# Even layer: the norm of the delta rule's output moved into the block of the out projection, with the attention's four slices split inside it

## The chip, the cores and the metric

The kernel runs on one core of one Trainium2 chip. The metric is the device time of one execution in microseconds (us), the median of several runs. TensorE is called PE in the profile, its weight loads PEld, VectorE DVE, ScalarE ACT, GpSimd POOL and the engine that issues DMAs SP. All arithmetic that matters here is float32; a product is made exact enough by splitting both factors into a rounded high part and a remainder (the low part) and adding three products.

## The reference, cut to what matters

The program is a two-layer encoder. The change lies in the first (even) layer, after its delta rule and its attention:

```python
o_a = rms_norm(o_a, out_norm) * silu(z_a)          # delta rule: 4 heads of 128 channels, 1024 tokens
o_b = sliding_window_attention(...) * silu(z_b)     # 8 heads of 64 channels
mixed = concat([o_a, o_b], axis=-1)                 # 1024 tokens x 1024 channels
h = x + mixed @ w_out                               # w_out: 1024 x 1024
```

`rms_norm` here divides each head's 128 channels by the root of their mean square plus 1e-6, token by token, and multiplies by a gain per channel.

## The kernel before, in words

Activations lie channel-major: 128 channels on the partitions, 1024 tokens along the row. So `mixed` is eight slices of 128x1024: four of the delta rule (`v`, in area `A_F[2]`) and four of the attention (`zb`, in `A_F[6]`, already multiplied by their gate). The program is a chain of blocks, and at the end of each all engines meet at a barrier. Inside a block each engine runs its own list in order. Where several programs share a block (`side_by_side`), each is a generator that yields a number, its pace, ahead of each piece, and `in_turn` gives every engine the piece with the smallest number next: these numbers alone fix the order, and an engine whose next instruction waits lets nothing behind it pass.

Three blocks matter. **The attention's block** runs `swa_attend` beside `gdn_state`, the delta rule. **The norm's block**, `norm_blocks` with tag "eo" (lines 621 to 714): ACT squares the four slices of `v` (L664); PE adds the squares over the partitions into one row for each head, spread over four groups of 32 rows (L684); ACT takes the root (L666, with a table load ahead of it), DVE the reciprocal (L703); ACT and DVE split the result into `rows_hi` (L669) and `rows_lo` (L707); PE spreads each head's row to 128 partitions, a low and a high product for each half of 512 tokens (L695, L696); DVE multiplies slice, gain and spread row (L713). Beside it POOL multiplies `v` by its gate (L675) and SP loads the first three 128-row pieces of `w_out` (L649). **The out projection's block**, `project_out` with tag "eout" (L1477): for each slice k ACT makes the high part of the slice (`mh`, L1533) and of the weight piece (`wh`, held in `xt_hi`, L1535), POOL the low part of the slice (`ml`, L1550), DVE that of the weight piece (`wl`, held in `xt_lo`, L1581). PE then forms the three products (`three_passes`, L167 to L169; so one product of 128x512 is one matmul) for token tiles 0 to 3, two halves each, in the eight PSUM banks: 24 matmuls for each slice. When all eight slices are in, DVE adds the residual to each tile (L1586), and PE goes through tiles 4 to 7, all slices for each: 384 matmuls in all. SP reloads the three weight buffers as `wl` frees them (L1514). The attention's scores are L1397, its last gating L1426. `project_out` is also used by the odd layer, with four slices early and four after a signal (`early`, `ready`).

Of the kernel before, what the change touches and what calls it, by code (L numbers as in the profile page):

```python
# [12 lines left out]
F32 = mybir.dt.float32  # L13
F32R = mybir.dt.float32r
I32 = mybir.dt.int32
ALU = mybir.AluOpType
ACT = mybir.ActivationFunctionType
AX = mybir.AxisListType.X

D, T, P = 1024, 1024, 128  # L20
KT = D // P
NT = T // P
W = D // 2
# [1291 lines left out]
    return kd, vw, bias, bias0  # L1315


def swa_attend(co, sinks, zb):

# [154 lines left out]
    return dict(sync=sync, gpsimd=gpsimd, tensor=tensor, vector=vector, scalar=scalar)  # L1474


def project_out(co, tag, w, mixed, hi_at, lo_at, res, dst, stored, fetched=False, fetch=(), early=KT, ready=None, keep=None):  # L1477

# [9 lines left out]
    wr = [co.at(A_F[4] + 1024 * i, (D,)) for i in range(3)]  # L1488
    rr = [co.at(A_T + 1024 * i, (D,)) for i in range(3)]
    loaded = fetched or [co.sem(f"{tag}_w{i}") for i in range(3)]  # L1490
# [4 lines left out]
    base = 20 if early < KT else 0  # L1495
# [5 lines left out]
    def sync(sp):  # L1501
        yield 0
        for k in range(3):
            if not fetched:
                sp.dma_start(wr[k], w[k * P:(k + 1) * P, :]).then_inc(loaded[k], 16)
            if k < len(fetch):
                sp.dma_start(*fetch[k]).then_inc(mixed_in[k], 16)
        for k in range(3, len(fetch)):
            sp.dma_start(*fetch[k]).then_inc(mixed_in[k], 16)
        for k in range(3):  # L1510
            sp.dma_start(rr[k], res[k * P:(k + 1) * P, :]).then_inc(resin[k], 16)
        for k in range(3, KT):
            sp.wait_ge(low_w, k - 2)
            sp.dma_start(wr[k % 3], w[k * P:(k + 1) * P, :]).then_inc(loaded[k % 3], 16)  # L1514
        for t in range(NT):
            sp.wait_ge(added, t + 1)
            sp.dma_start(dst[t * P:(t + 1) * P, :], to[t]).then_inc(stored[t % 3], 16)
            if t + 3 < NT:
                if not keep:
                    sp.wait_ge(stored[t % 3], 16 * (t // 3 + 1))  # L1520
                sp.dma_start(rr[t % 3], res[(t + 3) * P:(t + 4) * P, :]).then_inc(resin[t % 3], 16)
        if not keep:
            for i in range(3):
                sp.wait_ge(stored[i], 16 * len(range(i, NT, 3)))

    def scalar(act):
        for k in range(KT):
            yield 5 + 2.5 * k if k < early else base + k
            if k < len(fetch):
                act.wait_ge(mixed_in[k], 16)  # L1530
            if k == early:
                act.wait_ge(*ready)
            nc.scalar.activation(mh[k], mixed[k], ACT.Copy).then_inc(high_m, 1)  # L1533
            act.wait_ge(loaded[k % 3], 16 * (k // 3 + 1))
            nc.scalar.activation(wh[:, k, :], wr[k % 3], ACT.Copy).then_inc(high_w, 1)  # L1535
        if keep:
            yield base + 40
            for t in range(NT - 1):
                act.wait_ge(added, t + 1)
                if t:  # L1540
                    act.wait_ge(summed, t)
                nc.scalar.activation(junk, keep[t], ACT.Square, accum_out=ss[:, t:t + 1]).then_inc(summed, 1)
                act.wait_ge(squared, t + 1)
                nc.scalar.activation(sd[:, t:t + 1], ss[:, t:t + 1], ACT.Sqrt).then_inc(rooted, 1)

    def gpsimd(pool):
        for k in range(KT):
            yield 5 + 2.5 * k if k < early else base + k
            pool.wait_ge(high_m, k + 1)
            nc.gpsimd.tensor_tensor(ml[k], mixed[k], mh[k].bitcast(F32), ALU.subtract).then_inc(low_m, 1)  # L1550

    def tensor(pe):
# [6 lines left out]
                last.then_inc(multiplied, 1)  # L1559

        for k in range(KT):
            yield 8 + 3.5 * k if k < early else base + 2 + k
            if k == early:
                pe.wait_ge(*ready)
                for k_ in range(early):
                    products(3, k_)
            pe.wait_ge(low_m, k + 1)
            pe.wait_ge(low_w, k + 1)
            for t in range(3 if k < early < KT else 4):
                products(t, k)  # L1570
        yield base + 40
        for t in range(4, NT):
# [3 lines left out]

    def vector(dve):
        for k in range(KT):
            yield (6, 9.5, 11, 15.5)[k] if k < early < KT else base + k
# [34 lines left out]
def even_layer(co, a, cst, x, dst):  # L1614
# [28 lines left out]
    norm_blocks(co, "eo", [(x_, 128, on, za_) for x_, za_ in zip(v, za)], 1,  # L1643
                ahead=[(co.at(A_F[4] + 1024 * k, (D,)), a["even_w_out"][0][k * P:(k + 1) * P, :], sem) for k, sem in enumerate(w_in)])
    kept = [co.at(A_F[4 if t < 4 else 6] + 1024 * (t % 4), (D,)) for t in range(NT)]
    out_stored = [co.sem(f"eout_stored{i}", kept=True) for i in range(3)]
    side_by_side(co, clearing(co, at=100), project_out(co, "eout", a["even_w_out"][0], v + zb, [A_F[0] + 1024 * k for k in range(KT)], [A_F[2] + 1024 * k for k in range(KT)],
                                                       x, dst, out_stored, fetched=w_in, keep=kept))
    return dict(kept=kept, stored=[(out_stored[i], 16 * len(range(i, NT, 3))) for i in range(3)])


# [955 lines left out]
def odd_layer(co, a, x, dst, tiles):  # L2607
# [20 lines left out]
    side_by_side(co, clearing(co), gates_of(co, zg), r7_state(co, second), r7_finish(co, first, (co.gates_in, 64), A_BIG, 0, lambda t: 5 + 3.4 * t))  # L2628
    side_by_side(co, clearing(co, at=100), r7_finish(co, second, None, A_BIG + 4096, 6, lambda t: t),
                 project_out(co, "oout", a["odd_w_out"][0], zc + r, [A_F[2] + 1024 * k for k in range(KT)], [A_F[0] + 1024 * k for k in range(KT)], x, dst,  # L2630
                             co.output_stored, fetch=[(zc[b], oc[b]) for b in range(WB)], early=WB, ready=(co.finish_done, 2)))
# [31 lines left out]
```

## Time and profile before

| | us |
|---|---|
| median of 3 runs | 1521.49 (1521.26 to 1522.82) |
| the profiled execution | 1514.38 |
| its span, first to last instruction | 1512.6 |
| PE busy in the span | 1300.0 (86%) |
| DVE, ACT, POOL busy | 891.8, 480.4, 308.6 |
| mean granted TensorE clock | 0.917 of full speed |

The profiled execution's own time is 1.8 us above its span. Busy time counts instructions on an engine; a granted clock of 1.00 is 2.4 GHz and 0.50 is 1.2 GHz. Times below are us from the span's start. The three blocks of the change lie between 400 and 646: the attention's block ends at 528.4, the norm's block runs to 548.6, the projection's to 645.6.

### The profile page before, as it was taken

How to read it: one execution, taken by the hardware profiler on the slowest of the kernel's cores; microseconds unless marked ns; L12 is line 12 of the kernel's file. 1: busy time of each engine (PE TensorE's matmuls, PEld its weight loads, DVE VectorE, ACT ScalarE, POOL GpSimd, SP SyncE). 2: the span in 40 equal slices, each digit the busy share in tenths (PEclk: the TensorE clock that was granted, in tenths of full speed). 3: DMA queues.
4: the chain of work that ended last, by engine and by line, in shares of the span. 5: the costliest groups of instructions: out<-in, count | busy, mean ns of one | idle time of the engine just before them, and what ended most of it. 6: DMA issues, size and time to landing. Idle time of an engine off the chain costs nothing. (4 is left out here: it accounts for less than half of the span.)

```text
span 1512.6 us, 20654 instructions
## 1 busy us (share of the span) xinstructions
PE 1300.0 (86%) x8498; PEld 1079.1 (71%) x8498; DVE 891.8 (59%) x1191; ACT 480.4 (32%) x822; POOL 308.6 (20%) x156
## 2 busy tenths in 40 slices
PE   4999999899779869959997999998343798999698
PEld 4677888778569848848886888886122587889587
DVE  5277754920266573159975664943778787265841
ACT  5234254221346651132431122321652312122310
POOL 2232212211023372031211111220300400000420
PEclk9999999989899969989999999999655699689899
DMA  5212112320300032232331435221000000010523
GB/s 185 43 43 66 42 36 71 97 71 15 140 22 2 2 139 79 103 81 86 98 99 47 114 79 167 63 75 66 0 1 1 1 1 2 13 45 2 195 84 111
DMA packets 117558, 97.79 MB, mean 65 GB/s; under 512 B 37016, under 2 KB 102680, under 8 KB 117336
## 3 DMA queue, kind: packets, MB, share of 16 engines
q1 hardware_dynamic: 103832, 77.45, 17.1%
q10 hardware_dynamic: 13632, 19.01, 3.8%
q8 instruction: 67, 1.10, 0.3%
q14 instruction: 27, 0.22, 0.0%
HBM read 70.23 MB, written 24.51 MB: 63 GB/s over the span
## 5 line engine op out<-in xcount | busy, mean ns | idle before, releaser
L167 PE MATMUL banks<-xt_lo,w_hi 128*128 128x512 f32 x816 | 323.3, 396 | 6.3 <-POOL w_lo L497 6.3
L168 PE MATMUL banks<-xt_hi,w_lo 128*128 128x512 f32 x816 | 319.7, 392 | 0.0
L169 PE MATMUL banks<-xt_hi,w_hi 128*128 128x512 f32 x816 | 319.4, 391 | 0.0
L497 POOL TENSOR_TENSOR w_lo<-features,w_hi 128x1024 fp32r<-128x1024 f32 x55 | 149.4, 2717 | 525.6 <-ACT w_hi L506 525.6
L167 PEld LDWEIGHTS banks<-xt_lo,w_hi 128*128 128x128 f32 x816 | 154.4, 189 | 41.9 <-POOL w_lo L497 6.8
L169 PEld LDWEIGHTS banks<-xt_hi,w_hi 128*128 128x128 f32 x816 | 154.4, 189 | 32.9
L168 PEld LDWEIGHTS banks<-xt_hi,w_lo 128*128 128x128 f32 x816 | 154.6, 189 | 31.2
L550 ACT ACTIVATE temporaries<-banks 128x1024 f32<-128x1024 f32 x47 | 56.0, 1192 | 328.3 <-PE banks L169 320.3
L506 ACT ACTIVATE w_hi<-features 128x1024 fp32r<-128x1024 f32 x55 | 57.8, 1054 | 27.9 <-PE banks L169 26.7
L167 PE MATMUL banks<-xt_lo,oout_mh 128*128 128x512 f32 x128 | 50.8, 397 | 12.6 <-DVE xt_lo L1581 12.6
L295 PE MATMUL banks<-temporaries,features 128*128 128x128 f32 x256 | 35.7, 299 | 26.3 <-DVE temporaries L272 26.3
L167 PE MATMUL banks<-xt_lo,eout_mh 128*128 128x512 f32 x128 | 51.1, 400 | 6.5 <-DVE xt_lo L1581 6.5
L295 PEld LDWEIGHTS banks<-temporaries,features 128*128 128x128 f32 x256 | 33.1, 210 | 29.0 <-DVE temporaries L272 29.0
L2478 DVE COPY_PREDICATED big<-constants,banks 128x384 f32<-128x384 int32 x64 | 33.7, 579 | 32.7 <-PE banks L2411 32.4
L168 PE MATMUL banks<-xt_hi,eout_ml 128*128 128x512 f32 x128 | 51.0, 398 | 0.0
L169 PE MATMUL banks<-xt_hi,eout_mh 128*128 128x512 f32 x128 | 50.8, 397 | 0.0
L168 PE MATMUL banks<-xt_hi,oout_ml 128*128 128x512 f32 x128 | 50.5, 395 | 0.0
L169 PE MATMUL banks<-xt_hi,oout_mh 128*128 128x512 f32 x128 | 50.4, 394 | 0.0
L597 DVE TENSOR_TENSOR features<-temporaries 128x1024 f32<-128x1024 f32 x13 | 15.9, 1224 | 56.7 <-ACT temporaries L550 56.7
L1581 DVE TENSOR_TENSOR xt_lo<-features,xt_hi 128x1024 fp32r<-128x1024 f32 x16 | 45.5, 2897 | 4.4 <-ACT xt_hi L1535 4.4
L840 PE MATMUL banks<-features,big 32*32 32x32 f32 (+1 forms) x448 | 20.1, 223 | 29.9 <-DVE features L797 18.7
L1550 POOL TENSOR_TENSOR oout_ml<-features,oout_mh 128x1024 fp32r<-128x1024 f32 x8 | 25.8, 3247 | 97.5 <-ACT oout_mh L1533 97.5
(451 smaller groups left out, 2618.8 us busy)
## 6 DMA issues: line engine op xcount, KB each, us to landing
features<-in_even_w_in SPq DMA_DIRECT2D x26, 512.0 KB, 3.8
features<-in_odd_w_in SPq DMA_DIRECT2D x25, 512.0 KB, 4.3
features<-in_x SPq DMA_DIRECT2D x8, 512.0 KB, 7.4
even_gates<-temporaries ACTq DMA_DIRECT2D x8, 512.0 KB, 2.6
features<-even_gates SPq DMA_DIRECT2D x8, 512.0 KB, 8.9
features<-in_even_w_out SPq DMA_DIRECT2D x8, 512.0 KB, 3.4
temporaries<-in_x SPq DMA_DIRECT2D x8, 512.0 KB, 4.7
h_between_layers<-features SPq DMA_DIRECT2D x8, 512.0 KB, 2.9
```

The costliest lines, as they stand in the source:

```text
L167: nc.tensor.matmul(out, w[0], x[1], start=start, stop=False)
L168: nc.tensor.matmul(out, w[1], x[0], start=False, stop=False)
L169: return nc.tensor.matmul(out, w[0], x[0], start=False, stop=stop)
L295: last = nc.tensor.matmul(co.ps[:, n % 8, k * P:(k + 1) * P], ring[i % deep][:, (4 * h + k) * P:(4 * h + k + 1) * P], diagonal[i % 4], sta ...
L497: nc.gpsimd.tensor_tensor(wl[n % 2], wr[n % NW], wh[n % 2].bitcast(F32), ALU.subtract).then_inc(low, 1)
L506: nc.scalar.activation(wh[n % 2], wr[n % NW], ACT.Copy).then_inc(high, 1)
L550: nc.scalar.activation(to, mine, ACT.Copy, scale=0.5 if kind in ("gate", "turned_gate") else 1.0).then_inc(evacuated, 1)
L597: link(nc.vector.tensor_tensor(dst, x[:, 3:3 + T], x[:, 4:4 + T], ALU.subtract))
L840: mm = lambda out, lhs, rhs: nc.tensor.matmul(out, lhs, rhs, start=True, stop=True)
L1550: nc.gpsimd.tensor_tensor(ml[k], mixed[k], mh[k].bitcast(F32), ALU.subtract).then_inc(low_m, 1)
L1581: nc.vector.tensor_tensor(wl[:, k, :], wr[k % 3], wh[:, k, :].bitcast(F32), ALU.subtract).then_inc(low_w, 1)
L2478: nc.vector.copy_predicated(x.ring[c % 2][:, h, :, :], mask, scores(h).rearrange("p (s t) -> p s t", s=3)).then_inc(kept, 1)
```

## The change

The norm's block is gone. A new program `delta_norm` does the same norm inside the projection's block, and the projection takes the attention's four slices first: `mixed` is `zb + v` instead of `v + zb`, the rows of `w_out` begin at row 512, `project_out` runs with `early = 4` here too (it gets its paces as a table), and the first three weight pieces are loaded by SP at the end of the attention's block, once the last scores are made, into `A_F[3]`, where the queries lay. The norm's rows use PSUM banks 6 and 7 alone, so while it runs the early slices are multiplied for token tiles 0 to 2 only (18 matmuls each); tile 3 of the four early slices follows when all eight halves are normed (`ready`). The multiply by the spread row goes by halves of 512. The kept output tiles 4 to 7 lie in `A_F[3]` instead of `A_F[6]`, and the low parts of the attention's slices are made in place. The odd layer's paces are unchanged.

```diff
+NORM_PACES = dict(scalar=(0, 4, 7, 7.5), gpsimd=(0, 1, 2, 6), tensor=(3, 8, 10, 11), vector=(1, 5, 7, 8))
+def delta_norm(co, x, gain, gate):
...
+    def scalar(act):
+        yield 1
+        for n in range(N):
+            nc.scalar.activation(sq[n], x[n], ACT.Square).then_inc(squared, 1)
+        yield 8
+        act.wait_ge(summed, N)
+        nc.scalar.activation(rows, co.ps[:, 6, 0:Q], ACT.Sqrt, bias=eps, scale=scale).then_inc(rooted, 1)
+        yield 11
+        act.wait_ge(inverted, 1)
+        for q, (_, of) in enumerate(quarters):
+            nc.scalar.activation(high[:, of], rows, ACT.Copy, scale=own_quarter[:, q:q + 1]).then_inc(high_r, 1)
+    def gpsimd(pool):
+        for n in range(N):
+            yield 5
+            pool.wait_ge(squared, n + 1)
+            nc.gpsimd.tensor_tensor(x[n], x[n], gate[n], ALU.mult).then_inc(gated, 1)
+    def tensor(pe):
+        yield 4
+        for n in range(N):
+            pe.wait_ge(squared, n + 1)
+            for own, of in quarters:
+                last = nc.tensor.matmul(co.ps[own, 6, 0:Q], co.at(A_CST + C_SUM + 31 - n, (32,)), sq[n][:, of], start=n == 0, stop=n == N - 1)
+            last.then_inc(summed, 1)
+        yield 12
+        pe.wait_ge(low_r, 4)
+        for n in range(N):
+            for h in range(2):
+                if n >= 1:
+                    pe.wait_ge(normed, 2 * n - 1 + h)
...
+                nc.tensor.matmul(co.ps[:, 6 + h, :], spreader, low[:, hs], start=True, stop=False)
+                nc.tensor.matmul(co.ps[:, 6 + h, :], spreader, high[:, hs], start=False, stop=True).then_inc(spread, 1)
+    def vector(dve):
+        yield 9
+        dve.wait_ge(rooted, 1)
+        nc.vector.reciprocal(rows, rows).then_inc(inverted, 1)
+        yield 11
+        dve.wait_ge(inverted, 1)
...
+        yield 12
+        for n in range(N):
+            dve.wait_ge(gated, n + 1)
+            for h in range(2):
...
+                dve.wait_ge(spread, 2 * n + h + 1)
+                nc.vector.scalar_tensor_tensor(x[n][:, hs], x[n][:, hs], gain, co.ps[:, 6 + h, :], ALU.mult, ALU.mult).then_inc(normed, 1)
...
@@ swa_attend, SP @@
+        sp.wait_ge(scored, steps)
+        for to, src, sem in ahead:
+            sp.dma_start(to, src).then_inc(sem, 16)
@@ project_out @@
+    early = WB
...
-            yield 8 + 3.5 * k if k < early else base + 2 + k
+            yield paces["tensor"][k] if k < early else base + 2 + k
...
@@ even_layer @@
-    side_by_side(co, swa_attend(co, a["swa_sinks"][0], co.at(A_F[6], (WB, T))), gdn_state(co))
-    norm_blocks(co, "eo", [(x_, 128, on, za_) for x_, za_ in zip(v, za)], 1, ...
+    side_by_side(co, swa_attend(co, a["swa_sinks"][0], co.at(A_F[6], (WB, T)), w_ahead), gdn_state(co))
...
+    side_by_side(co, clearing(co, at=100), delta_norm(co, v, on, za),
+                 project_out(co, "eout", a["even_w_out"][0], zb + v, [A_F[0] + 1024 * k for k in range(KT)], [A_F[6] + 1024 * k for k in range(WB)] + [A_F[2] + 1024 * k for k in range(WB)],
+                             x, dst, out_stored, NORM_PACES, (co.delta_normed, 2 * WB), A_F[3], first_row=W, fetched=w_in, keep=kept))
```

How the lists of the engines stand before and now. In the changed kernel L1617 is `mh`, L1619 `wh`, L1634 `ml`, L1665 `wl`, L1506 the squares, L1509 the root, L1513 the high and L1547 the low row parts, L1519 the gates, L1526 the sums, L1536 and L1537 the spreads, L1542 the reciprocal, L1554 the multiplies. Slices 0 to 3 are now the attention's.

ACT, from the end of the attention's block, before:

```order
L664 ACTIVATE temporaries_52<-features_51 128x1024 x4
L666 ACT_TABLE_LOAD
L666 ACTIVATE temporaries_52<-banks,constants_49 128x256
L669 ACTIVATE rows_hi_61<-temporaries_52,constants_49 128x256 x4
L644 UNCONDITIONAL_BRANCH
L360 UNCONDITIONAL_BRANCH
L1533 ACTIVATE eout_mh0_4826<-features_51 128x1024
L1535 ACTIVATE xt_hi_53<-features_51 128x1024
L1533 ACTIVATE eout_mh1_4827<-features_51 128x1024
```

and now:

```order
L1617 ACTIVATE eout_mh0_4719<-features_51 128x1024
L1619 ACTIVATE xt_hi_53<-features_51 128x1024
L1506 ACTIVATE features_51<-features_51 128x1024 x4
L1617 ACTIVATE eout_mh1_4720<-features_51 128x1024
L1617 ACTIVATE eout_mh2_4721<-features_51 128x1024
L1617 ACTIVATE eout_mh3_4722<-features_51 128x1024
L1509 ACT_TABLE_LOAD
L1509 ACTIVATE features_51<-banks,constants_49 128x256
L1513 ACTIVATE eo_rows_hi_4717<-features_51,constants_49 128x256 x4
L1617 ACTIVATE eout_mh4_4723<-features_51 128x1024
```

(an L1619 stands behind each L1617). The four pairs of the attention's slices stand ahead of the root, and the first of them ahead of the squares.

POOL at the same place, before:

```order
L675 TENSOR_TENSOR features_51<-features_51 128x1024 x4
L644 UNCONDITIONAL_BRANCH
L356 UNCONDITIONAL_BRANCH
L1550 TENSOR_TENSOR eout_ml0_4834<-features_51,eout_mh0_4826 128x1024
L1550 TENSOR_TENSOR eout_ml1_4835<-features_51,eout_mh1_4827 128x1024
```

and now:

```order
L1634 TENSOR_TENSOR eout_ml0_4727<-features_51,eout_mh0_4719 128x1024
L1634 TENSOR_TENSOR eout_ml1_4728<-features_51,eout_mh1_4720 128x1024
L1634 TENSOR_TENSOR eout_ml2_4729<-features_51,eout_mh2_4721 128x1024
L1519 TENSOR_TENSOR features_51<-features_51 128x1024 x4
L1634 TENSOR_TENSOR eout_ml3_4730<-features_51,eout_mh3_4722 128x1024
L1634 TENSOR_TENSOR eout_ml4_4731<-features_51,eout_mh4_4723 128x1024
```

The four gates now stand between the low parts of slices 2 and 3.

PE in the changed block, from the sums on (one row for each slice's 18 matmuls):

```order
L1526 MATMUL banks<-features_51,constants_49 32x256 x16
L167 MATMUL banks<-xt_lo_54,eout_mh1_4720 128x512
L167 MATMUL banks<-xt_lo_54,eout_mh2_4721 128x512
L167 MATMUL banks<-xt_lo_54,eout_mh3_4722 128x512
L1536 MATMUL banks<-eo_rows_lo_4718,one_hot_63 128x512
L1537 MATMUL banks<-eo_rows_hi_4717,one_hot_63 128x512
```

Slice 0's products stand ahead of the sums, slice 3's between slice 2's and the first spread. DVE's list is now four L1665, L1542, four L1547, eight L1554 and four more L1665.

## Rows read from the trace of the kernel before

**Rows 1.** Stretches: busy us and instructions of each engine, granted clock (PEclk), DMA.

```profile
core 0: us, PE busy (x) PEld busy (x) DVE busy (x) ACT busy (x) POOL busy (x), PEclk, DMA share, GB/s
528.40:548.60 20.20, 10.36 (x48) 5.59 (x48) 10.96 (x10) 7.45 (x10) 9.28 (x4) 0.58 0.22 78
548.60:553.40 4.80, 0.00 (x0) 0.00 (x0) 2.63 (x2) 4.67 (x5) 3.54 (x2) 0.58 0.70 252
553.40:559.50 6.10, 6.06 (x14) 4.80 (x15) 6.10 (x2) 3.35 (x5) 6.10 (x3) 0.50 0.68 234
559.50:643.70 84.20, 84.14 (x371) 69.28 (x369) 27.71 (x28) 17.18 (x29) 16.08 (x5) 1.00 0.26 94
```

**Rows 2.** Timeline of PE: start, us, line, tile, count [idle before <- releaser].

```profile
508.65 1.96 PE L1397 MATMUL banks<-big,features 64*64 64x128 f32 x32
532.38 1.08 PE L684 MATMUL banks<-temporaries,constants 128*32 128x256 f32 x8
540.46 0.77 PE L695 MATMUL banks<-rows_lo,one_hot 128*128 128x512 f32 x1 [7.00 <-DVE rows_lo L707]
553.44 0.77 PE L167 MATMUL banks<-xt_lo,eout_mh 128*128 128x512 f32 x1 [6.54 <-DVE xt_lo L1581]
643.25 0.39 PE L169 MATMUL banks<-xt_hi,eout_mh 128*128 128x512 f32 x1
```

**Rows 3.** Timeline of ACT, same columns.

```profile
528.43 3.90 ACT L664 ACTIVATE temporaries<-features 128x1024 f32<-128x1024 f32 x4 [1.78 <-PEq L347]
532.35 1.28 ACT L666 ACT_TABLE_LOAD   x1
548.73 1.06 ACT L1533 ACTIVATE eout_mh<-features 128x1024 fp32r<-128x1024 f32 x1 [11.00 <-PEq L644]
549.70 1.04 ACT L1535 ACTIVATE xt_hi<-features 128x1024 fp32r<-128x1024 f32 x1
558.22 1.06 ACT L1535 ACTIVATE xt_hi<-features 128x1024 fp32r<-128x1024 f32 x1 [2.75 <-DMA features<-in_even_w_out]
```

**Rows 4.** Timeline of POOL, same columns.

```profile
529.57 9.28 POOL L675 TENSOR_TENSOR features<-features 128x1024 f32<-128x1024 f32 x4 [6.05 <-ACT temporaries L664]
549.87 2.35 POOL L1550 TENSOR_TENSOR eout_ml<-features,eout_mh 128x1024 fp32r<-128x1024 f32 x1 [11.02 <-ACT eout_mh L1533]
```

**Rows 5.** Timeline of DVE, same columns.

```profile
534.24 1.75 DVE L703 RECIPROCAL temporaries<-temporaries 128x256 f32<-128x256 f32 x1 [5.30 <-ACT temporaries L666]
536.64 2.49 DVE L707 SCALAR_TENSOR_TENSOR rows_lo<-temporaries,constants,rows_hi 128x256 fp32r<-128x256 f32 x1 [0.65 <-ACT rows_hi L669]
550.77 2.53 DVE L1581 TENSOR_TENSOR xt_lo<-features,xt_hi 128x1024 fp32r<-128x1024 f32 x1 [2.33 <-ACT xt_hi L1535]
```

**Rows 6.** Groups by shape, 549 to 646: count | busy us, mean ns | idle before.

```profile
L1581 DVE TENSOR_TENSOR xt_lo<-features,xt_hi 128x1024 fp32r<-128x1024 f32 x8 | 25.9, 3304 | 2.3 <-ACT xt_hi L1535 2.3
L1550 POOL TENSOR_TENSOR eout_ml<-features,eout_mh 128x1024 fp32r<-128x1024 f32 x8 | 25.7, 3250 | 11.0 <-ACT eout_mh L1533 11.0
```

**Rows 7.** Groups by shape, DVE, 405 to 421 (POOL idle).

```profile
L707 DVE SCALAR_TENSOR_TENSOR rows_lo<-temporaries,constants,rows_hi 128x256 fp32r<-128x256 f32 x4 | 1.7, 481 | 0.7 <-ACT rows_hi L669 0.7
```

**Rows 8.** Stretches that begin with PE's first matmul after idling, and one paced by DVE.

```profile
407.20:412.60 5.40, 5.35 (x13) 4.22 (x14) 2.56 (x2) 0.00 (x0) 0.00 (x0) 0.50 0.04 14
677.90:682.50 4.60, 4.58 (x11) 3.61 (x12) 3.85 (x11) 1.88 (x6) 2.30 (x1) 0.50 0.60 168
1416.00:1419.60 3.60, 3.58 (x9) 2.83 (x10) 3.57 (x2) 2.88 (x4) 3.48 (x2) 0.50 1.03 420
416.00:421.00 5.00, 2.79 (x11) 1.42 (x9) 4.93 (x5) 0.00 (x0) 0.00 (x0) 1.00 0.00 0
```

**Rows 9.** Timeline of PE, spreads of an earlier norm at full clock.

```profile
416.47 0.50 PE L695 MATMUL banks<-rows_lo,one_hot 128*128 128x512 f32 x1
416.81 0.39 PE L696 MATMUL banks<-rows_hi,one_hot 128*128 128x512 f32 x1
```

**Rows 10.** Groups by shape, DVE, 528 to 549.

```profile
L1426 DVE TENSOR_TENSOR features<-features,banks 128x512 f32<-128x512 f32 x1 | 0.7, 689 | 2.2 <-PE banks L1377 2.2
```

More of the change, by code:

```diff
@@ L1315, in swa_views, with swa_attend @@
     return kd, vw, bias, bias0
-def swa_attend(co, sinks, zb):
+def swa_attend(co, sinks, zb, ahead):
     nc = co.nc
@@ L1474, in swa_attend @@
     return dict(sync=sync, gpsimd=gpsimd, tensor=tensor, vector=vector, scalar=scalar)
-def project_out(co, tag, w, mixed, hi_at, lo_at, res, dst, stored, fetched=False, fetch=(), early=KT, ready=None, keep=None):
+NORM_PACES = dict(scalar=(0, 4, 7, 7.5), gpsimd=(0, 1, 2, 6), tensor=(3, 8, 10, 11), vector=(1, 5, 7, 8))
+FINISH_PACES = dict(scalar=(5, 7.5, 10, 12.5), gpsimd=(5, 7.5, 10, 12.5), tensor=(8, 11.5, 15, 18.5), vector=(6, 9.5, 11, 15.5))
+def delta_norm(co, x, gain, gate):
+    nc = co.nc
+    Q, N = T // 4, WB
+    here = A_F[4]
+    sq = [co.at(here + 1024 * i, (T,)) for i in range(N)]
+    high, low = (co.rounded(f"eo_rows_{n}", here + 2048 + 1024 * i, (T,)) for i, n in enumerate(("hi", "lo")))
+    rows = co.at(here, (Q,))
+    scale, eps = (co.at(A_CST + C_PARAM + 2 + i, (1,)) for i in range(2))
+    own_quarter = co.at(A_CST + C_QUARTER, (4,))
+    quarters = [(slice(32 * q, 32 * q + 32), slice(Q * q, Q * q + Q)) for q in range(4)]
+    squared, summed, rooted, inverted, high_r, low_r, spread, gated = (
+        co.sem(f"eo_{n}") for n in ("squared", "summed", "rooted", "inverted", "high_r", "low_r", "spread", "gated"))
+    co.delta_normed = normed = co.sem("eo_normed")
+    def scalar(act):
[27 more added lines that the diff above has]
+                    pe.wait_ge(normed, 2 * n - 1 + h)
+                hs = slice(512 * h, 512 * h + 512)
+                spreader = co.hot_r[:, n:n + 1].to_broadcast([P, P])
+                nc.tensor.matmul(co.ps[:, 6 + h, :], spreader, low[:, hs], start=True, stop=False)
[6 more added lines that the diff above has]
+        dve.wait_ge(inverted, 1)
+        for q, (_, of) in enumerate(quarters):
+            dve.wait_ge(high_r, q + 1)
+            nc.vector.scalar_tensor_tensor(low[:, of], rows, own_quarter[:, q:q + 1], high[:, of].bitcast(F32), ALU.mult, ALU.subtract).then_inc(low_r, 1)
+        yield 12
+        for n in range(N):
+            dve.wait_ge(gated, n + 1)
+            for h in range(2):
+                hs = slice(512 * h, 512 * h + 512)
+                dve.wait_ge(spread, 2 * n + h + 1)
+                nc.vector.scalar_tensor_tensor(x[n][:, hs], x[n][:, hs], gain, co.ps[:, 6 + h, :], ALU.mult, ALU.mult).then_inc(normed, 1)
+    return dict(scalar=scalar, gpsimd=gpsimd, tensor=tensor, vector=vector)
@@ L1487, in project_out @@
     wh, wl = co.xt
-    wr = [co.at(A_F[4] + 1024 * i, (D,)) for i in range(3)]
+    wr = [co.at(w_at + 1024 * i, (D,)) for i in range(3)]
     rr = [co.at(A_T + 1024 * i, (D,)) for i in range(3)]
+    early = WB
+    w_rows = [slice((first_row + k * P) % D, (first_row + k * P) % D + P) for k in range(KT)]
     loaded = fetched or [co.sem(f"{tag}_w{i}") for i in range(3)]
@@ L1494, in project_out @@
         co.sem(f"{tag}_{x}") for x in ("high_w", "high_m", "low_w", "low_m", "multiplied", "added"))
-    base = 20 if early < KT else 0
+    base = 20
     to = keep or [rr[t % 3] for t in range(NT)]
@@ L1527, in scalar @@
         for k in range(KT):
-            yield 5 + 2.5 * k if k < early else base + k
+            yield paces["scalar"][k] if k < early else base + k
             if k < len(fetch):
@@ L1547, in gpsimd @@
         for k in range(KT):
-            yield 5 + 2.5 * k if k < early else base + k
+            yield paces["gpsimd"][k] if k < early else base + k
             pool.wait_ge(high_m, k + 1)
@@ L1568, in tensor @@
             pe.wait_ge(low_w, k + 1)
-            for t in range(3 if k < early < KT else 4):
+            for t in range(3 if k < early else 4):
                 products(t, k)
@@ L1578, in vector @@
         for k in range(KT):
-            yield (6, 9.5, 11, 15.5)[k] if k < early < KT else base + k
+            yield paces["vector"][k] if k < early else base + k
             dve.wait_ge(high_w, k + 1)
@@ L2630, in odd_layer @@
                  project_out(co, "oout", a["odd_w_out"][0], zc + r, [A_F[2] + 1024 * k for k in range(KT)], [A_F[0] + 1024 * k for k in range(KT)], x, dst,
-                             co.output_stored, fetch=[(zc[b], oc[b]) for b in range(WB)], early=WB, ready=(co.finish_done, 2)))
+                             co.output_stored, FINISH_PACES, (co.finish_done, 2), A_F[4], fetch=[(zc[b], oc[b]) for b in range(WB)]))
 INPUTS = ["x", "even_norm", "even_w_in", "gdn_conv_w", "gdn_a_log", "gdn_dt_bias", "gdn_out_norm", "swa_q_norm", "swa_k_norm",
```

12 lines of the change are left out of this document (5 added, 7 removed).

## The prediction

> **What bounds the kernel now.** I read the stretches first. From 528.4 to 548.6 PE is at work for 10.4 of 20.2 us, at a granted clock of 0.58; from 548.6 to 553.4 not at all; from 553.4 to 559.5 at 0.50; and from 559.5 to 643.7 without a gap at 1.00, 371 matmuls in 84.2 us, so 0.227 us each [rows 1]. Then PE's timeline, for what it waits on. It idles 7.0 us for the low row parts, then 6.5 us for the first low weight part, and starts its last product at 643.25 [rows 2]. So the norm is a chain with PE mostly idle, the split of the first slice another, and after 553.4 PE is the bound: 384 matmuls, slowed by some 2.9 us in its first 6.1. The price of the section is 24.9 us ahead of the first product (553.4 - 528.4) and 90.1 us of products, to 643.5.
>
> The third view is DVE and POOL, since what the change moves is mostly theirs. A gate on POOL takes 9.28/4 = 2.32 us, a low part that starts alone 2.35 [rows 4]. DVE's first low weight part is asked for at 550.77 and ends at 553.30, 1.1 us after POOL's ends at 552.2 [rows 4, 5]. With both queues full, eight pairs take 25.9 us, 3.24 a pair [rows 6]: DVE and POOL take turns, 2.32 for POOL and 0.92 more for DVE. The low row parts show the same from the other side: the first waits out a gate and takes 2.49 us [rows 5], where four of them beside an idle POOL average 0.48 and take 1.7 together [rows 7]. The reciprocal, in the midst of the gates, takes 1.75 us and slows none of them (four in 9.28) [rows 4, 5]: it reads one operand.
>
> **The change, part by part**, on the clock of the profiled execution. The attention's block still ends at 528.4.
>
> Weights: the first three pieces are now asked for once the last scores are made at 510.6 [rows 2], 18 us ahead of their use, and nothing else is queued on SP there. Cost nothing; if they were late, ACT's first `wh` at 529.4 would wait. The barrier and the norm's separate block go; both are in the 24.9 us.
>
> ACT: 528.43 `mh0`, 0.97 us later `wh0` [rows 3], four squares in 3.9 from 530.3, then three pairs of `mh` and `wh` from 534.2 at 0.95 to 0.97 each: `mh1` done 535.2, `wh1` 536.2, `mh2` 537.1, `wh2` 538.0, `mh3` 539.0, `wh3` 539.9. `wh3` needs a reloaded buffer: before, that piece came 4.9 us after the first low weight part freed it (553.3 to 558.2) [rows 3, 5], here at 537.9, before ACT asks at 538.9. Table load to 541.2.
>
> POOL and DVE, in turns: `ml0` 529.6 to 531.9, `wl0` to 533.0. From 535.3 POOL is never free: `ml1`, `ml2`, four gates and `ml3` are seven instructions of 2.32, 16.2 us. DVE breaks in with `wl1`, `wl2`, `wl3` (0.92 each, 2.8) and, near the end, two low row parts (0.4 each, 0.8). Sum 19.8: **`ml3` is done at 555.1**.
>
> PE: slice 0's 18 products start at 533.1, at the low clock, and end near 539.4. Sums: one slice's take 1.08 us at the low clock [rows 2], four at most 4.3, about 2 at full clock: 541.4. Root 542.1; the reciprocal starts behind `wl3` at 545.4 and ends at 547.2; the low row parts, in turns with the last gates and `ml3`, are done near 556.0. Slices 1 and 2 take 36 matmuls, 8.2 us, from 541.4 to 549.6. Slice 3 stands next and waits for `ml3`: PE idles 5.5 us. The spreads stand behind slice 3, so root, reciprocal and row parts are no longer on the path; `ml3` is, and with it the four gates ahead of it. Before, PE came back from its 6.5 us of idling at 0.50 for 6.1 us [rows 1, 2]; three other stretches that begin so show 0.50 for 3.6 to 5.4 [rows 8]. I take 4.7: a matmul at 0.50 takes 0.427, so 4.7 x (1 - 0.227/0.427) = 2.2 us lost. Slice 3: 4.1 + 2.2, from 555.2 to 561.5.
>
> The Trainium skill's page TensorE: Matmul & The Clock Gate (section HAM oscillation — how this bites in real kernels) speaks against cutting PE's work into bursts: each burst after an idle stretch begins at half rate. By it the 2.2 us are lost here, as in the sum; were the clock kept through the gap, the sum would end 2.2 us earlier.
>
> Spreads and multiplies, eight halves on two banks: a low and a high product, 0.34 + 0.39 us [rows 9], a multiply of a half at 0.69, the price of DVE's other 128x512 instruction that reads PSUM [rows 10], and two handovers of 0.05: 1.52 for two halves, one on each bank. First fill 0.85, three more rounds 4.6, last two multiplies 1.3: 6.8. All halves are normed at **568.3**.
>
> From there PE has 384 - 72 = 312 products: 312 x 0.227 = 70.8. The first 24 (5.4 us; tile 3 of the early slices) need nothing new and cover the split of slice 4: `mh4` and `wh4` 2.1, a POOL turn to 3.5, a DVE turn to 4.6. Later slices need a pair of turns, 3.24, for 5.4 us of products. Nothing else stalls. End 568.4 + 70.8 = 639.2 against 643.5: **4.3 us less**.
>
> What follows is shifted whole. The profiled execution (1514.38) would be 1510.1. It lies 7.1 us below the median of the runs, which the measurement will resemble: 1521.49 - 4.3 = **1517.2 us**. The runs differ by 1.6 us; 0.2% (3.0 us) is about what a measurement of this kernel can tell from no change.
>
> The turns are the term I am least sure of. If DVE and POOL did not get in each other's way, POOL's chain would be 16.2 us and `ml3` done at 551.5. The Trainium skill's page SBUF — State Buffer (section Who interferes with whom) says that a VectorE instruction with two SBUF inputs and a GpSimd instruction that reads SBUF exclude each other for a whole instruction. By that rule the chain is 19.8, without it 16.2. Rows 6 give 3.24 a pair where the longer alone is 2.32, so I take turns.
>
> **The rivals.** *Turns cost nothing*, since early slices come with pauses on DVE: `ml3` at 551.5, PE idles only 2 us and keeps its clock, slice 3 ends at 555.7, halves normed 562.5, end 633.4: 10.1 us less, 1511.4. Against: rows 5 to 7. Chance 0.08.
>
> *The clock falls during the spreads*, when PE is busy little more than half the time; 4.7 us of the last run of products are then at 0.50, 2.2 us lost, and up to 1.9 in the spreads: 1519.4 to 1521.3. For: PE is in pieces from 528 on. Against: 416 to 421, PE busy 56% beside DVE's multiplies, at 1.00 [rows 8]. Chance 0.14.
>
> *PE stays at 1.2 GHz from slice 3 until after the norm*, and the kernel gets slower: slice 3 takes 18 x 0.427 = 7.7 (to 562.9), the spreads, at 1.9 a round, 8.2 (to 571.1), and 6.1 us of the rest lose 2.9: end 644.9, 1.4 later, 1522.9; with all 24 covered products at 0.427, 1524.8. It decides if the clock has not risen 7.7 us after the resume; the longest row is 6.1 [rows 1]. Chance 0.06.
>
> *The change does not do what it says:* the fourth piece of weights comes late and holds `wl3`, and behind it the reciprocal. Up to 6 us of that is hidden by `ml3`, so no change to the sum; it is part of the 0.06 that I leave for cases not listed (half of them near no change).
>
> **How the numbers follow.** Forecast 0.66; its own range is 3.6 to 6.1 us at 0.50 (0.6 either way) and one turn more or less before `ml3` (0.9): 1515.9 to 1518.4. The 8 in 10 reach from half-way to the cheap-turns case, 1514.0, into the falling-clock case, 1520.0; left out are most of that rival at one end, the slower one at the other. Faster by over 0.2%: forecast, less its slow edge (0.64), and cheap turns (0.08): 0.72. Within 0.2%: the falling clock, the forecast's edge and parts of the others: 0.22. Slower: 0.06.
>
> **What would show it.** Right: a PE idle of 5 to 6 us near 550, released by `ml3`; slice 3 beginning at 0.50; `ml3` near 555; the last half normed near 568; then 312 products without a gap, and the next block 4 us earlier than 645.6. Wrong: spreads before 550 or after 565, a second stretch at 0.50 after the norm, POOL's gates at 2.32 with DVE's low parts beside them at 1.2, or ACT waiting for weights at 529.

## The result, and the profile after

| | runs | median, us | range, us |
|---|---|---|---|
| before | 15 | 1521.26 | 1518.72 to 1523.02 |
| changed | 15 | 1515.20 | 1502.10 to 1519.77 |

The ratio is **0.9939** [0.9913, 0.9965]: the change makes the kernel faster, by 0.61%, or 9.3 us (5.3 to 13.2). That goes with the means of the fifteen runs, 1521.2 and 1511.9; the medians are 6.1 us apart. The forecast was 4.3. The median lies in the range that was given, but the fall by the ratio is more than twice the one worked out, and the changed kernel's runs lie 17.7 us apart where those of before lie 4.3 apart. The profiled execution took 1519.23 us with a span of 1517.5, *longer* than the profiled execution of before (1514.38). So a single pair of profiles shows a loss, a single pair of medians a gain, and neither is the size of the change. Stage by stage the profile tells more.

Stretches of the changed kernel, with the same columns as [rows 1]:

```profile
core 0: us, PE busy (x) PEld busy (x) DVE busy (x) ACT busy (x) POOL busy (x), PEclk, DMA share, GB/s
536.60:549.00 12.40, 7.68 (x30) 5.76 (x34) 7.21 (x3) 12.38 (x13) 7.93 (x3) 0.59 0.62 201
549.00:563.10 14.10, 9.74 (x64) 7.21 (x53) 13.46 (x6) 2.65 (x6) 14.10 (x6) 0.93 0.25 85
563.10:569.60 6.50, 6.42 (x19) 5.10 (x20) 0.71 (x2) 0.00 (x0) 0.03 (x1) 0.64 0.00 0
569.60:576.70 7.10, 5.25 (x18) 2.34 (x16) 5.62 (x8) 0.04 (x1) 0.00 (x0) 1.00 0.00 0
576.70:648.00 71.30, 71.00 (x312) 58.48 (x312) 23.39 (x26) 17.24 (x29) 12.43 (x4) 1.00 0.27 96
```

The block that began at 528.43 [rows 3] begins here at 536.61, 8.2 us late, with nothing changed ahead of it but where three pieces of weights are loaded. Its stages are all there: PE's early slices, then slice 3 in a stretch at 0.64 of the clock on average, then spreads and multiplies at 1.00, then 312 products with PE busy for 71.0 us, 0.228 each, as in [rows 1].

Timeline of ACT, changed kernel: the start, the root, the start of the later slices.

```profile
536.61 1.06 ACT L1617 ACTIVATE eout_mh<-features 128x1024 fp32r<-128x1024 f32 x1 [1.77 <-PEq L347]
537.57 1.04 ACT L1619 ACTIVATE xt_hi<-features 128x1024 fp32r<-128x1024 f32 x1
550.42 0.57 ACT L1509 ACTIVATE features<-banks,constants 128x256 f32<-128x256 f32 x1 [1.04 <-PE banks L1526]
576.66 1.06 ACT L1617 ACTIVATE eout_mh<-features 128x1024 fp32r<-128x1024 f32 x1 [19.70 <-DVE features L1554]
```

Timeline of POOL: two low parts, the four gates, the fourth low part.

```profile
543.42 5.73 POOL L1634 TENSOR_TENSOR eout_ml<-features,eout_mh 128x1024 fp32r<-128x1024 f32 x2 [3.33 <-ACT eout_mh L1617]
549.11 11.54 POOL L1519 TENSOR_TENSOR features<-features 128x1024 f32<-128x1024 f32 x4
560.61 2.52 POOL L1634 TENSOR_TENSOR eout_ml<-features,eout_mh 128x1024 fp32r<-128x1024 f32 x1
```

Timeline of DVE: low weight parts, reciprocal, low row parts.

```profile
544.32 9.24 DVE L1665 TENSOR_TENSOR xt_lo<-features,xt_hi 128x1024 fp32r<-128x1024 f32 x3 [3.15 <-ACT xt_hi L1619]
553.48 1.74 DVE L1542 RECIPROCAL features<-features 128x256 f32<-128x256 f32 x1
555.87 7.94 DVE L1547 SCALAR_TENSOR_TENSOR eo_rows_lo<-features,constants,eo_rows_hi 128x256 fp32r<-128x256 f32 x4 [0.64 <-ACT eo_rows_hi L1513]
```

Timeline of PE: first product, the resume behind `ml3`, the resume behind the last multiply, the last product.

```profile
541.32 0.76 PE L167 MATMUL banks<-xt_lo,eout_mh 128*128 128x512 f32 x1 [5.74 <-DVE xt_lo L1665]
...
563.18 0.79 PE L167 MATMUL banks<-xt_lo,eout_mh 128*128 128x512 f32 x1 [4.45 <-POOL eout_ml L1634]
...
576.68 0.50 PE L167 MATMUL banks<-xt_lo,eout_mh 128*128 128x512 f32 x1 [0.92 <-DVE features L1554]
...
647.31 0.39 PE L169 MATMUL banks<-xt_hi,eout_mh 128*128 128x512 f32 x1
```

Read from the block's start, the steps stand beside the forecast's (its times less 528.4; these less 536.6) as follows:

| step | forecast, us | measured, us |
|---|---|---|
| first product starts | 4.7 | 4.7 |
| `ml3` done | 26.7 | 26.5 |
| PE idle ahead of slice 3 | 5.5 | 4.45 |
| slice 3 | 6.3 | 6.4 |
| spreads and multiplies | 6.8 | 7.1 |
| products go on | 40.0 | 40.1 |
| 312 products | 70.8 | 70.9 |

From ACT's first instruction to the start of PE's last product, the block took 643.25 - 528.43 = 114.82 us before and takes 647.31 - 536.61 = 110.70 now: **4.1 us less**. What was forecast happened, at the size that was forecast. The question was what the other 5 us of the measured fall are.

### The profile page after: what moved, and what is told of

It is laid out like the page before. It is cut to its first block and busy times, and to the rows that moved or that the text cites. A ratio compares the mean times of both kernels' runs of the same rounds, so it can differ in the third digit from the quotient of the medians.

```text
span 1517.5 us, 20641 instructions
## 1 busy us (share of the span) xinstructions
PE 1305.8 (86%) x8498; PEld 1083.4 (71%) x8498; DVE 895.1 (59%) x1194; ACT 480.1 (32%) x822; POOL 306.9 (20%) x156
## 5 line engine op out<-in xcount | busy, mean ns | idle before, releaser
L497 POOL TENSOR_TENSOR w_lo<-features,w_hi 128x1024 fp32r<-128x1024 f32 x55 | 148.1, 2695 | 534.4 <-ACT w_hi L506 534.4
L506 ACT ACTIVATE w_hi<-features 128x1024 fp32r<-128x1024 f32 x55 | 57.8, 1054 | 27.9 <-PE banks L169 26.7
L295 PE MATMUL banks<-temporaries,features 128*128 128x128 f32 x256 | 36.5, 304 | 26.7 <-DVE temporaries L272 26.7
L1665 DVE TENSOR_TENSOR xt_lo<-features,xt_hi 128x1024 fp32r<-128x1024 f32 x16 | 44.0, 2791 | 9.6 <-ACT xt_hi L1619 9.6
L1634 POOL TENSOR_TENSOR oout_ml<-features,oout_mh 128x1024 fp32r<-128x1024 f32 x8 | 25.8, 3248 | 97.5 <-ACT oout_mh L1617 97.5
```

Of the source, the lines that this page charges most:

```text
L295: last = nc.tensor.matmul(co.ps[:, n % 8, k * P:(k + 1) * P], ring[i % deep][:, (4 * h + k) * P:(4 * h + k + 1) * P], diagonal[i % 4], sta ...
L497: nc.gpsimd.tensor_tensor(wl[n % 2], wr[n % NW], wh[n % 2].bitcast(F32), ALU.subtract).then_inc(low, 1)
L506: nc.scalar.activation(wh[n % 2], wr[n % NW], ACT.Copy).then_inc(high, 1)
```

## The experiments

In the table "block" is that distance, "ahead" and "behind" what lies before and after it in the profile's span; the mean (with its standard error) is over all runs of that kernel in this section. In the two top rows the runs in the first table are not counted; those of before are all runs made beside the experiments and those of its own repeat. "Rest" is the mean less the block (for kernels with several profiles, less the mean of their blocks).

| kernel | ahead | block | behind | runs | mean, us | rest |
|---|---|---|---|---|---|---|
| before (two profiles) | 528.4, 530.7 | 114.8, 114.4 | 869.4, 869.3 | 99 | 1514.8 ± 0.6 | 1400.2 |
| changed (second, third) | 532.2, 533.5 | 110.2, 110.8 | 869.9, 858.2 | 24 | 1509.7 ± 1.2 | 1399.2 |
| gap filled | 532.9 | 108.7 | 871.3 | 12 | 1508.7 ± 1.5 | 1400.0 |
| gates last | 529.1 | 105.2 | 860.3 | 12 | 1505.0 ± 1.7 | 1399.8 |
| rows between | 534.4 | 103.8 | 858.4 | 10 | 1503.1 ± 1.5 | 1399.3 |
| weights at the start | 534.7 | 113.8 | 869.8 | 1 | 1520.0 | |
| delay (two profiles) | 530.4, 531.7 | 115.3, 114.9 | 869.5, 869.0 | 24 | 1512.3 ± 1.0 | 1397.2 |
| delay twice | 532.5 | 118.8 | 871.4 | 12 | 1522.7 ± 0.8 | 1403.9 |

**The same two kernels again.** No edit: the changed kernel twice more and the kernel before once.

> The changed kernel itself, timed again. Theory A (the block gained about 4 us, and what the runs show beyond that comes from how long PE stands at 1.2 GHz in stages that the change does not touch): from the block's first ACT instruction to the last of its 384 products 110.5 to 111 us again, as 110.7 in the profile after and 114.8 before; the times of single runs spread over more than 8 us, and their mean granted clocks order them: each 0.001 of mean clock is about 1.5 us. Theory B (the change itself gave more than 4 us somewhere behind the block, by earlier transfers or a shorter odd layer): all runs at one time, 6 to 9 us below the kernel before, at one clock, and a stretch behind the block that is shorter by 2 to 5 us at the same granted clock.

> The kernel before itself, profiled and timed as a kernel of its own. Theory A: the same spread is possible here, since its stages before and behind the block are the same: single runs between about 1506 and 1523 us, ordered by mean clock, and the ratio to the kernel before within 0.5% of 1; the block takes 114.8 us whatever the run's time. Theory B: all runs within 1518 to 1523 us as in the fifteen shown so far, ratio 1.000 within 0.1%.

> The changed kernel a third time, beside as many runs of the kernel before as come with it. Theory A: mean 4 us below the mean of the kernel before, give or take 2; the block 110 to 111 us in the profile, while the part ahead of the block and the part behind it differ from the earlier profiles by several us, with the stretches at 1.2 GHz. Theory B: again 9 us below.

Measured: the changed kernel has a ratio of 0.9982 [0.9955, 1.0010] and then 0.9967 [0.9928, 1.0005]; the kernel before against itself 0.9985 [0.9956, 1.0014]. The later runs of the kernel before spread from 1502 to 1527 us, more than five times as far as the first fifteen, and its profiled execution of 1514.38 us, which the prediction noted as 7.1 us under the median, is an ordinary one. Taking all runs of both kernels, the first table's too, 39 of the changed kernel have a mean of 1510.6 ± 1.0 and 114 of the one before 1515.6 ± 0.5: 5.1 ± 1.1 us less. Without the first table's runs the difference is again 5.1 (1514.8 - 1509.7), ± 1.3. Two standard errors either way hold the forecast's 4.3 and the block's 4.1; they do not hold 9.3. Taken one by one, each beside the runs of before made with it, the two repeats lie 3.9 ± 1.6 and 6.3 ± 2.2 us lower: the first of them leaves out 9 by itself, the second holds 4 and 9 alike.

Where the spread sits shows between two executions of the *same* changed kernel. From the last product on, 402.7 us are alike (PE busy 377.30 us in the one, 377.31 in the other), and so is the 70 us stage in the first of the two rows below; the one behind it, also in the odd layer's RWKV-7, is not. Changed kernel, first profile:

```profile
1215.00:1285.00 70.00, 61.69 (x626) 55.33 (x625) 60.61 (x103) 13.77 (x28) 2.30 (x4) 0.94 0.01 1
1285.00:1345.00 60.00, 54.75 (x578) 49.22 (x578) 19.38 (x40) 9.96 (x20) 0.31 (x1) 0.72 0.10 36
```

Changed kernel, third profile, the same two stages:

```profile
1212.00:1282.00 70.00, 61.76 (x627) 55.36 (x626) 60.66 (x104) 13.79 (x28) 2.30 (x4) 0.94 0.00 1
1282.00:1330.00 48.00, 42.74 (x576) 38.40 (x576) 19.22 (x39) 9.97 (x20) 0.31 (x1) 0.93 0.14 46
```

What to look at: some 577 matmuls, 40 DVE and 20 ACT instructions; DVE and ACT take the same time in both, but PE is busy for 54.75 us in the one and 42.74 in the other, at a granted clock of 0.72 and 0.93. That is 12 us, in a stage 640 us behind the block. The page's row by slices has it in the 35th and 36th digit, 7 and 8 against 9 and 9.

Page of the changed kernel, first profile, clock by fortieths of the span:

```profile
PEclk9999999979999979989998999999655699789899
```

Page of the changed kernel, third profile:

```profile
PEclk9999999989999979999998999999665599999899
```

Both kernels show the long form of the stage (869 us behind the block in both profiles of before). Most of the rest of the spread sits ahead of the block. Kernel before:

```profile
120.00:160.00 40.00, 37.85 (x169) 31.02 (x168) 30.98 (x29) 16.41 (x20) 11.96 (x4) 1.00 0.26 62
280.00:320.00 40.00, 34.67 (x260) 28.84 (x259) 28.48 (x19) 12.43 (x15) 9.58 (x4) 0.91 0.24 78
320.00:360.00 40.00, 37.70 (x433) 31.68 (x433) 5.46 (x8) 8.19 (x12) 4.70 (x2) 0.96 0.15 54
```

Changed kernel, first profile, the same code:

```profile
120.00:160.00 40.00, 37.87 (x160) 30.54 (x161) 27.61 (x26) 15.70 (x19) 9.49 (x3) 0.91 0.27 63
280.00:320.00 40.00, 32.49 (x246) 26.87 (x246) 32.08 (x21) 9.61 (x10) 6.14 (x2) 0.83 0.18 60
320.00:360.00 40.00, 37.62 (x383) 31.28 (x382) 5.32 (x5) 11.12 (x16) 7.98 (x4) 0.91 0.22 73
```

That is the 8.2 us by which the block began late: fewer matmuls in the same 40 us, at a lower clock, long before the change has any instruction. All of it is there when the norm ahead of the attention begins. ACT, kernel before:

```profile
392.49 3.90 ACT L664 ACTIVATE temporaries<-features 128x1024 f32<-128x1024 f32 x4 [0.29 <-PEq L422]
```

Changed kernel, first profile:

```profile
400.67 3.89 ACT L664 ACTIVATE temporaries<-features 128x1024 f32<-128x1024 f32 x4 [0.29 <-PEq L422]
```

From there to ACT's first instruction of [rows 3], or of the changed block, it is 135.94 us in both. In the second and third profile the block begins 4.4 and 3.1 us earlier. Over the 99 runs of before, time and mean granted clock have a correlation of -0.83, and 0.001 of the clock goes with 1.2 us (1.5 was expected).

**Gates last.** POOL's gates go behind the low part `ml3`, which PE waits for.

> The changed kernel with POOL's low part of slice 3 ahead of the four gates. Theory of the turns (the low part behind the gates is what PE waits for): low part of slice 3 ready 17 to 18 us after the block's start instead of 26.5, PE's idle stretch ahead of slice 3 gone, slices 1 to 3 back to back at full clock and done at 25 us after the start; the spreads then wait for the low row parts at 27 to 28 us, all halves normed at 34 to 35 us instead of 40.0, the block 105 to 106 us instead of 110.7. Rival (the row parts or the multiplies were as late as the low part): block within 1 us of 110.7. Whole runs: some 5 us less than the changed kernel at the same mean clock.

```diff
-NORM_PACES = dict(scalar=(0, 4, 7, 7.5), gpsimd=(0, 1, 2, 6), tensor=(3, 8, 10, 11), vector=(1, 5, 7, 8))
+NORM_PACES = dict(scalar=(0, 4, 7, 7.5), gpsimd=(0, 1, 2, 3), tensor=(3, 8, 10, 11), vector=(1, 5, 7, 8))
```

Stretches of this kernel, slices 1 to 3, then spreads:

```profile
540.40:555.00 14.60, 14.60 (x89) 11.08 (x87) 13.95 (x6) 3.68 (x7) 14.60 (x6) 1.00 0.29 106
555.00:563.60 8.60, 5.60 (x18) 2.45 (x16) 6.98 (x10) 0.00 (x0) 0.68 (x1) 1.00 0.00 0
```

Timeline of PE and DVE, the spreads and what they wait for:

```profile
548.30 8.05 DVE L1547 SCALAR_TENSOR_TENSOR eo_rows_lo<-features,constants,eo_rows_hi 128x256 fp32r<-128x256 f32 x4 [0.65 <-ACT eo_rows_hi L1513]
556.41 0.50 PE L1536 MATMUL banks<-eo_rows_lo,one_hot 128*128 128x512 f32 x1 [1.18 <-DVE eo_rows_lo L1547]
```

PE has no gap any more and its clock stays at 1.00: the idle time of 4.45 us and the half rate behind it are both gone, for a wait of 1.18 us on the low row parts. The block is 105.2 us, 5.3 less than the changed kernel's (110.5, the mean of the two in the table), and the ratio to the kernel before 0.993 [0.9902, 0.9959]. So the prediction had the right chain: `ml3`, with four gates ahead of it, set the end.

**Rows between.** As above, and POOL leaves DVE room: the two last gates wait until the low row parts are made.

> The version with the gates last, and POOL now waits for the four low row parts ahead of the last two gates. Theory of the turns (the low row parts are late because each takes its turn behind a gate of 2.3 us): the low row parts are done some 22 us after the block's start instead of 27.3, PE goes from slice 3's products to the spreads without idling, all halves normed at 32 to 33 us instead of 34.5, block 103 to 104 us instead of 105.2. Rival (the gates themselves hold the multiplies): the last multiplies wait for the last gate, block 105 us or more.

```diff
+            if n == 2:
+                pool.wait_ge(low_r, 4)
```

Timeline of DVE and POOL in this kernel (its lines from 1518 on are two higher):

```profile
553.65 3.78 DVE L1549 SCALAR_TENSOR_TENSOR eo_rows_lo<-features,constants,eo_rows_hi 128x256 fp32r<-128x256 f32 x4 [0.65 <-ACT eo_rows_hi L1513]
...
557.50 4.73 POOL L1521 TENSOR_TENSOR features<-features 128x1024 f32<-128x1024 f32 x2 [1.55 <-DVE eo_rows_lo L1549]
```

The same four instructions take 3.78 us instead of 8.05, POOL pays 1.55 of waiting, and the block is 103.8 us, the shortest of all. The ratio is 0.993 [0.9893, 0.9966]. Of the versions tried this one has the lowest mean, 11.7 us under the kernel before and 6.6 under the changed one; from "gates last" (1.9) the runs cannot part it, only the block can.

**Gap filled.** PE is kept at work for most of the time until `ml3` comes, with 16 matmuls into a free bank.

> The changed kernel with 16 more matmuls of 128x512 (3.6 us at full clock) into an unused bank while PE would idle for the low part of slice 3; their result is read by nobody. If the clock falls because of that idle stretch of 4.5 us: slice 3 runs at full clock, 4.1 us instead of 6.4, and the block takes 108 to 109 us instead of 110.7. If the clock was low for another reason, or the low part is not what PE waits for: 110.7 or up to 3 us more.

```diff
+            if keep and k == early - 1:
+                for _ in range(16):
+                    nc.tensor.matmul(co.ps[:, 7, :], mh[0][:, 0:P], wh[:, 0, 0:512], start=True, stop=True)
```

Timeline of PE: the extra matmuls, and slice 3.

```profile
554.46 3.79 PE L1653 MATMUL banks<-xt_hi,eout_mh 128*128 128x512 f32 x16
559.59 0.50 PE L167 MATMUL banks<-xt_lo,eout_mh 128*128 128x512 f32 x1 [1.34 <-POOL eout_ml L1634]
```

Slice 3 still waits for `ml3`, but from its first matmul to the first spread (563.82) it takes 4.23 us, where the changed kernel's first profile has 6.39 (563.18 to 569.57). The block is 108.7 us, 1.8 less than the changed kernel's 110.5. This prices the lower clock behind the gap by itself: 2.2 us of slice 3, the term of the forecast.

The first matmul alone does not show it. In the changed kernel's second profile it takes 0.50 us as well, behind an idle time of 4.85, and only from the third matmul on do the matmuls take 0.63 us and start 0.43 apart, as at half rate:

```profile
558.76 0.50 PE L167 MATMUL banks<-xt_lo,eout_mh 128*128 128x512 f32 x1 [4.85 <-POOL eout_ml L1634]
559.10 0.55 PE L168 MATMUL banks<-xt_hi,eout_ml 128*128 128x512 f32 x1
559.45 0.63 PE L169 MATMUL banks<-xt_hi,eout_mh 128*128 128x512 f32 x1
```

Slice 3 takes 5.82 us there, and 5.8 to 6.6 in the seven executions that have the gap (4.4 to 7.1 us long). The rule of the Trainium skill that was weighed there (TensorE: Matmul & The Clock Gate, HAM oscillation — how this bites in real kernels), that a burst after idling begins at half rate, holds at the start itself in five of the seven, where the first matmul takes 0.79 or 0.80 us; in the second profile and in "delay twice" (0.50 and 0.58) the clock fell just behind the resume. The cost came in all seven, 1.6 to 2.4 us more than with the gap filled. It is a small price beside the 4.45 us of the gap itself.

**Weights at the start.** The first three pieces of the projection's weights are asked for in the block, no longer behind the last scores.

> The changed kernel with the first three pieces of the out projection's weights loaded at the start of its own block instead of at the end of the attention's. If the early load hides them: ACT's first high weight part waits some 3 us for the transfer, and with it the squares, the later slices and the gates; block 113 to 114.5 us instead of 110.5. If they were hidden anyway: 110.5.

```diff
-    side_by_side(co, swa_attend(co, a["swa_sinks"][0], co.at(A_F[6], (WB, T)), w_ahead), gdn_state(co))
+    side_by_side(co, swa_attend(co, a["swa_sinks"][0], co.at(A_F[6], (WB, T)), ()), gdn_state(co))
...
-                              x, dst, out_stored, NORM_PACES, (co.delta_normed, 2 * WB), A_F[3], first_row=W, fetched=w_in, keep=kept))
+                              x, dst, out_stored, NORM_PACES, (co.delta_normed, 2 * WB), A_F[3], first_row=W, keep=kept))
```

Timeline of ACT:

```profile
539.03 1.06 ACT L1619 ACTIVATE xt_hi<-features 128x1024 fp32r<-128x1024 f32 x1 [3.27 <-DMA features<-in_even_w_out]
```

ACT's first `wh` waits 3.27 us for its weights, and the block is 113.8 us, 3.2 more than the changed kernel's. So of the 4.1 us that the change takes out of the block, most hang on loading these weights early; without that it would have kept 0.9. One profile, no more: the block alone is read, not the time.

**Delay.** 19 matmuls whose result nobody reads are put in between token tiles 3 and 4, so that the changed kernel's block is as long as the one of before; then 38.

> The changed kernel with 19 matmuls whose result nobody reads between tiles 3 and 4, at full clock, 4.3 us, so that everything behind the block starts as late as in the kernel before. Theory A (all that the change gives is the block's 4 us, the rest is the clock elsewhere): block 114.5 to 115 us, and the mean of the runs that of the kernel before within its uncertainty of some 2 us; the single runs spread as widely. Theory B (the change gives more outside the block): 2 to 5 us below the kernel before.

> The first delay once more (19 extra matmuls at tile 4, read by nobody). Its first twelve runs had a mean of 1511.0, where its block of 115.3 would put it at 1515. Theory A: that was the spread, and these runs have a mean near 1515, that of the kernel before. Rival B (the hand-over at that instant shortens what follows): again near 1511, with the kernel before beside it near 1515.

> The changed kernel with 38 extra matmuls (read by nobody) at tile 4, twice those of the first delay: 38 x 0.227 = 8.6 us. Theory A (the block's own time is all that the change alters; the rest takes the same mean time whenever it starts): block 110.5 + 8.6, so about 119.3, and a mean over the runs of 1510.6 + 8.6 = 1519.2, about 4.5 above the kernel before beside it. Rival B (the time of the rest hangs on the instant at which the block hands over, so that a shift does not pass to the end): the mean lies 3 us or more away from 1519, nearer to the first delay's 1511 or to the changed kernel's 1510.6.

```diff
+            if keep and t == 4:
+                for _ in range(19):
+                    nc.tensor.matmul(co.ps[:, 0, :], mh[0][:, 0:P], wh[:, 0, 0:512], start=True, stop=True)
```

The ratios are 0.9991 [0.9957, 1.0026], 0.9997 [0.9972, 1.0022], and with 38 matmuls 1.0055 [1.0030, 1.0080]. The blocks are as long as meant, 115.3, 114.9 and 118.8 us. By their ratios the two with 19 cannot be told from the kernel before; the mean of their 24 runs is 1512.3, 2.5 under it (± 1.1). The one with 38 is above its expected 1519.2, by 3.5 (± 1.3, with the error of the 1510.6 that this was worked out from). So a delay goes through to the end, but not to the microsecond. The table's last column says the same: it holds 1399.2 to 1400.2 for five kernels whose blocks differ by 11 us, and 1397.2 and 1403.9 for the two delayed ones. Either those two show how far a shift of the hand-over moves the stages behind it, or how far the means of separate calls can be trusted; these runs do not settle which. The profiles show one place where some of it may lie: the block right behind. Its last stretch with 38 matmuls:

```profile
673.00:684.79 11.79, 6.71 (x41) 6.03 (x40) 8.16 (x14) 4.01 (x9) 3.90 (x5) 0.86 0.00 0
```

The same with 19, second time:

```profile
668.30:677.57 9.27, 4.10 (x32) 3.72 (x32) 7.00 (x13) 3.53 (x7) 3.81 (x4) 1.00 0.00 0
```

From ACT's first instruction to that of the next block, this block takes 31.1 us in "delay twice" and 28.6 to 29.2 in nine other profiles. But "gap filled" and "gates last" have 31.1 and 30.8, and their rest is no longer.

## Why the prediction was right and wrong

*What bounds the section* was right: `ml3` releases PE at 563.18, and moving only the gates ahead of it away took 5.3 us off the block.

*Turns of DVE and POOL* were right: `ml3` comes at 26.5 us where 26.7 were worked out. The rival in which turns cost nothing would have it at 23.1. That rival's forecast, 10.1 us less, is nearest to the 9.3 of the first table; the profile rules it out all the same, and the later runs take the 9.3 back. Whoever had judged by the time alone would have picked the wrong cause. The gates' row shows the turns best: four in 11.54 us against 9.28 [rows 4], and the low row parts 1.99 us each (7.94 for four) against 0.48 beside an idle POOL [rows 7]; the run with rows between gave most of it back by order alone. This agrees with what the Trainium skill states of the two engines (SBUF — State Buffer, Who interferes with whom), by which the forecast's 19.8 us for the chain stood against 16.2 without it; from the start of `ml1` on POOL (543.42) to the end of `ml3` (563.13) it took 19.7.

*PE at half rate behind the gap* was right in its cost: slice 3 took 6.4 us where 6.3 were expected, and 4.2 with the gap filled. That PE begins the burst at half rate was not so in every execution (second profile: 0.50 us for the first matmul, 5.8 for the slice). *The clock in the spreads* stayed at 1.00; the rival in which it falls did not come, nor the one that stays at 1.2 GHz until the norm is over.

*Early weights at no cost* was right: ACT's first `wh` starts behind `mh0` without a wait, and what lies between the earlier norm's start and the block is as long as before (135.94 us). What the text did not say is what they are worth, 3.2 us, most of the gain.

*PE's idle time ahead of slice 3*, 4.45 us for 5.5, is the one term off by a microsecond; it moved nothing, since `ml3` was on time and slices 1 and 2 only ended later. Two slips in the arithmetic moved nothing either: the 24.9 us ahead of the first product are 25.0 (553.4 - 528.4), and 0.6 and 0.9 added give 1515.7 to 1518.7, where 1515.9 to 1518.4 was written.

**The step that failed** is the last of the sum: "What follows is shifted whole. ... It lies 7.1 us below the median of the runs, which the measurement will resemble", with "The runs differ by 1.6 us". Three runs that lay within 1.6 us were taken for the kernel's level and spread, and the 4.3 were taken off that level. What the runs showed in its place: either kernel's executions lie 18 us and more apart (1502 to 1527 before, 1502 to 1520 changed), and the profiles show why: unchanged stages ahead of the block and behind it stand at 1.2 GHz for longer or shorter. The first fifteen runs of before had a mean of 1521.2, 6.4 over that of the 99 later ones; the changed kernel's fifteen had 1511.9 ± 1.8, 2.2 (± 2.1) over that of its 24 later ones, which need not be a difference. So what the first table shows beyond the 5.1 of the later runs, 4.2 us, comes from the runs of *before* that the change was measured against. That the changed kernel's median lay in the given range (1514.0 to 1520.0) was luck: the medians of its two repeats, 1512.45 and 1504.28, lie below it. The profiled execution of before, 7.1 us under the median, was the hint, and the prediction passed over it: a kernel that can run in 1514 beside a median of 1521 has a spread of 7 us at least, and the fall that a measurement shows had to be expected over that much wider a range, to both sides.

*Left open:* why those first fifteen runs lay so close together at the slow end, and whether the change alters how often the long or the short form of the late stage comes. The later runs of before come from three chips, with means of 1515.4, 1514.0 and 1514.5; the chip of the first fifteen is not on record, so a slower chip is not ruled out. The short form stands in three of the twelve profiles (changed, third; gates last; rows between) and in none of before and of the delays, which is too few to say. That "what follows is shifted whole" was not shown to hold in general: it holds on average for before, changed and the three faster versions, and is off by 3 to 4 us for the two delays.

## What to carry to other kernels

Before a small change is judged, look at how far repeated runs of the kernel lie apart, and at where its granted clock differs between two executions of the same code; a few runs that agree do not bound that, and a profile that lies outside their range says so. When the spread is larger than the change, price the change by the distance between two instructions that enclose it, and ask of the total time only that the rest stays put over dozens of runs. When two engines take turns, order their queues so that what the next engine waits for stands ahead of what nobody waits for, and leave a pause on the long one where the other has short work.

## What the runs showed of the hardware that was not expected

One stage of some 577 matmuls, in the same kernel, took 60 us or 48, at a granted clock of 0.72 or 0.93. All instructions of the other engines there took the same time in both, and nothing in the code says which comes. Over all, 0.001 of the mean granted clock goes with 1.2 us of 1515.

Short DVE instructions pay the turn in full: four that average 0.48 us beside an idle POOL took 7.94 beside POOL's gates and `ml3`. With two gates held back until the four were done, POOL idle for 1.55 us, they took 3.78.

The clock can fall just behind a resume instead of ahead of it: behind idle times of 4.42 and 4.45 us the first matmul took 0.80 and 0.79, behind 4.85 it took 0.50, and half rate (0.63 each) came two matmuls later.
